# Eight groups of adaLN vectors from TensorE to VectorE, the squares of relu² from VectorE to ScalarE, in a two-layer trunk

### What does this kernel compute?

```python
cs = jax.nn.silu(c)
for l in range(DEPTH):
    mod = (cs @ W['ada_w'][l] + W['ada_b'][l]).reshape(B, N_MOD, D)
    h = modulate(rmsnorm(x, W['norm_mix_g'][l]), mod[:, 0], mod[:, 1])
    out = time_mix(h) if l == 0 else attention(h)
    x = x + mod[:, 2][:, None, :] * out
    h = modulate(rmsnorm(x, W['norm_mlp_g'][l]), mod[:, 3], mod[:, 4])
    x = x + mod[:, 5][:, None, :] * (jnp.square(jax.nn.relu(h @ w1)) @ w2)
```

### What does the change do?

- `m2_0_0` and `m1_0_1` are no longer `mixed`: eight halved groups (their bursts, 32 slots of the stream, eight row copies) are gone, and three halved groups stay in `m1_0_0`.
- 24 strips more, 148: counts per group stand in a table, five in two groups of `o`, in all of `m1_0_1`, `m1_0_2`, `m1_0_3` and in the first group of `m2_0_1` and `m2_0_2`, four elsewhere. With five, passes stand in places (2, 2, 1, 1, 2, 2). Strip counts are constants, so stages with strips are written out group by group instead of looping over groups 1 and 2.
- 16 late rows more, 112 for 28 blocks: ten in an iteration of attention in place of eight, and eight in each group of `wo0` and `wo1` that has rows (before seven, and eight in one).
- The full square of relu moves from VectorE (L1553, L1545) to a second Square on ScalarE.
- `crow` is loaded earlier in `o`, and its sigmoid and product come in group 1.

```diff
-        st.append(Stage(f"m1_0_{c}", 4, 8, mixed=c < 2, epi="relu2", src="A"))
-        st.append(Stage(f"m2_0_{c}", 4, 8, mixed=c < 1, epi="resid", src="B", gate=5))
+        st.append(Stage(f"m1_0_{c}", 4, 8, mixed=c < 1, epi="relu2", src="A"))
+        st.append(Stage(f"m2_0_{c}", 4, 8, epi="resid", src="B", gate=5))
...
-HALF_GROUPS = 3 * 4 - 1
-STRIP_GROUPS = 8 * 4 - 1
+HALF_GROUPS = 4 - 1
+STRIP_COUNTS = {"o": (0, 0, 5, 5), "m1_0_0": (0, 4, 4, 4), "m2_0_0": (4,) * 4, "m1_0_1": (5,) * 4, "m2_0_1": (5, 4, 4, 4),
+                "m1_0_2": (5,) * 4, "m2_0_2": (5, 4, 4, 4), "m1_0_3": (5,) * 4, "m2_0_3": (4,) * 4}
+STRIP_PLACES = {4: (2, 1, 1, 1, 1, 2), 5: (2, 2, 1, 1, 2, 2)}
...
-LATE_ROW_BLOCKS = 24
+LATE_ROW_BLOCKS = 28
...
-ATT_ROWS, LEAD_ROWS = 8, 6
-WO_PLACES = ((2, 1, 1, 1, 1, 1),) * 3, ((2, 2, 1, 1, 1, 1), (2, 1, 1, 1, 1, 1))
+ATT_ROWS, LEAD_ROWS, WO_GROUP_ROWS = 10, 6, 8
+WO_PLACES = (2, 1, 1, 2, 1, 1)
...
-            if s.name in NORM_OF or s.name in ("m1_0_0", "m2_0_0", "m1_1_0", "m2_1_0", "wo0", "m1_1_3"):
+            if s.name in NORM_OF or s.name in ("m1_0_0", "m2_0_0", "m1_1_0", "m2_1_0", "wo0", "m1_1_3") or s.name in STRIP_COUNTS:
...
-                pool.wait_ge(slot_used, BY["o"].q0 + 4 + 3 * i)
+                pool.wait_ge(slot_used, BY["o"].q0 + 2 + 2 * i)
...
                         nc.scalar.activation(bh[:, 4 * it + m, :], work[:, m, :], ACT.Square).then_inc(sqhi_done, 1)
+                        act.wait_ge(sqhi_done, 4 * it + m + 1 + s.hid0)
+                        nc.scalar.activation(work[:, m, :], work[:, m, :], ACT.Square).then_inc(hid_sq, 1)
...
                                              work[:, m % 2, :], ACT.Square).then_inc(sqhi_done, 1)
+                        nc.scalar.activation(work[:, 2 + m % 2, :], work[:, m % 2, :], ACT.Square).then_inc(hid_sq, 1)
...
-                if it == 2 and i < 4:
+                if it == 1 and i < 4:
...
-                        dve.wait_ge(sqhi_done, i + 1)
-                        nc.vector.tensor_tensor(work[:, m, :], work[:, m, :], work[:, m, :], ALU.mult).then_inc(hid_sq, 1)
                         dve.wait_ge(hid_sq, i + 1)
...
-                        dve.wait_ge(bank_free[m], it + (s.free0[m] + 1))
-                        nc.vector.tensor_tensor(work[:, 2 + m % 2, :], work[:, m % 2, :], work[:, m % 2, :],
-                                                ALU.mult).then_inc(hid_sq, 1)
                         dve.wait_ge(hid_sq, 4 * it + (i + 1))
...
-                    if rows is not None and h < 2:
-                        late_rows(rows + 2 * h, 2 - h, late_scratch)
+                    if rows is not None:
+                        late_rows(rows + 2 * h, 2 if h < 2 else 1, late_scratch)
...
-                late_rows(rows + 7, 1, late_scratch)
+                late_rows(rows + 9, 1, late_scratch)
```

More of the change, by code:

```diff
@@ L137, in plan @@
     n = q = ada = gd = hidden = 0
-    strip = -1
     free = [0] * 4
@@ L159, in plan @@
             s.hid0 -= KB
-        if s.name[:3] in ("m1_", "m2_") and s.name[3] == "0":
-            s.strip0 = strip
-            strip += 4
     return st, n, free
@@ L168 @@
 VECTORS = BY["r"].n0 // RAW
-PLAIN = BY["m2_0_1"].n0
-ADA_SLOTS = PLAIN - BY["m2_0_1"].q0
+PLAIN = BY["m2_0_0"].n0
+ADA_SLOTS = PLAIN - BY["m2_0_0"].q0
 HALVED = BY["m1_0_0"].ada0 + 1
-HALF_GROUPS = 3 * 4 - 1
-STRIP_GROUPS = 8 * 4 - 1
+HALF_GROUPS = 4 - 1
+STRIP_COUNTS = {"o": (0, 0, 5, 5), "m1_0_0": (0, 4, 4, 4), "m2_0_0": (4,) * 4, "m1_0_1": (5,) * 4, "m2_0_1": (5, 4, 4, 4),
+                "m1_0_2": (5,) * 4, "m2_0_2": (5, 4, 4, 4), "m1_0_3": (5,) * 4, "m2_0_3": (4,) * 4}
+STRIP_PLACES = {4: (2, 1, 1, 1, 1, 2), 5: (2, 2, 1, 1, 2, 2)}
+STRIPS = sum(sum(z) for z in STRIP_COUNTS.values())
 HALF0 = 4 * HALVED
 STRIP0 = HALF0 + 2 * HALF_GROUPS
-STRIPS = 4 * STRIP_GROUPS
-LATE_ROWS0 = STRIP0 + 2 * STRIP_GROUPS
-LATE_ROW_BLOCKS = 24
+LATE_ROWS0 = STRIP0 + STRIPS // 2
+LATE_ROW_BLOCKS = 28
 LATE_ROWS = 4 * LATE_ROW_BLOCKS
@@ L1374, in strip_sums @@
             def strip_sums(s, it, i):
-                g = s.strip0
-                if i == 0 and s.name == "m1_0_0" and isinstance(it, int):
+                counts = STRIP_COUNTS[s.name]
+                if not counts[it]:
+                    return
+                if s.name == "o" and i == 0:
                     dve.wait_ge(silu_ready, 7)
-                for e in range(sum(STRIP_PLACES[:i]), sum(STRIP_PLACES[:i + 1])):
+                names = list(STRIP_COUNTS)
+                first = sum(sum(STRIP_COUNTS[n]) for n in names[:names.index(s.name)]) + sum(counts[:it])
+                places = STRIP_PLACES[counts[it]]
+                for e in range(2 * first + sum(places[:i]), 2 * first + sum(places[:i + 1])):
                     k, z = e // 2, e % 2
                     if z == 0:
-                        dve.wait_ge(strip_in[k % 2], it * 32 + 16 * (2 * g + k // 2 + 1))
-                        done = 8 * g + e - 1
-                        dve.wait_ge(strip_used, 8 * it + (ROWS_USED + done))
+                        dve.wait_ge(strip_in[k % 2], 16 * (k // 2 + 1))
+                        dve.wait_ge(strip_used, ROWS_USED + e - 1)
                     w = strip[:, k % 2, :].rearrange("p (a t) -> p a t", a=2)
@@ L1408, in wo_rows @@
             def wo_rows(half, it, i):
-                places = WO_PLACES[half]
-                if 0 < it <= len(places):
-                    done = sum(sum(z) for z in places[:it - 1]) + sum(places[it - 1][:i])
-                    late_rows(half * HALF_ROWS + 3 * ATT_ROWS + LEAD_ROWS + done, places[it - 1][i], late_dump if half else late_scratch)
+                if 0 < it <= 3 - half:
+                    done = WO_GROUP_ROWS * (it - 1) + sum(WO_PLACES[:i])
+                    late_rows(half * HALF_ROWS + 3 * ATT_ROWS + LEAD_ROWS + done, WO_PLACES[i], late_dump if half else late_scratch)
             def gate_rows(s, it, i):
@@ L1490, in beside @@
                         gate_blocks(it, i)
-                    if name[:5] in ("m1_0_", "m2_0_"):
+                    if name in STRIP_COUNTS:
                         strip_sums(s, it, i)
-                used = name in UNSCALED or name in AGAIN or name in ("m1_1_3", "wo0", *GATE_STAGES) or name[:5] in ("m1_0_", "m2_0_")
+                used = name in UNSCALED or name in AGAIN or name in ("m1_1_3", "wo0", *GATE_STAGES) or name in STRIP_COUNTS
                 return beside if used else None
```

12 lines of the change are left out of this document (5 added, 7 removed).

### Where does the old version spend its time?

The page is one execution under the profiler, slowest core; times in us unless marked ns, Lnnn a source line. Parts: engine busy times, 40 slices in busy tenths (PEclk is TensorE's granted clock), DMA queues, the critical chain, the costliest instruction groups (busy, mean ns, idle before and its releaser), DMA issues.

```text
span 3179.8 us, 80532 instructions
## 1 busy us (share of the span) xinstructions
PE 3099.7 (97%) x31192; PEld 2933.2 (92%) x31192; DVE 2301.4 (72%) x4445; ACT 1405.9 (44%) x2322; POOL 196.9 (6%) x371
## 2 busy tenths in 40 slices
PE   6999999998999999999999999999999999999998
PEld 3799988877999999999999989998999999999998
DVE  3676777776478978888788888778785566666655
ACT  2333336665355443343344744334455534343442
...
GB/s 394 327 296 294 291 196 21 23 23 126 328 292 288 305 297 270 244 239 251 243 247 248 169 146 150 220 158 150 187 175 165 165 202 203 204 204 207 169 164 117
DMA packets 184093, 667.94 MB, mean 210 GB/s; under 512 B 22646, under 2 KB 22816, under 8 KB 183360
## 3 DMA queue, kind: packets, MB, share of 16 engines
...
## 4 chain that ended last, share of the span: by engine, by line
PE 91%; DMA 3%; DVE 3%; issue 1%; ACT 1%; SPq 0%; DVEq 0%; POOLq 0%; ACTq 0%
PE ps L2384 52%; PE ps L2367 8%; PE ps L2369 7%; PE ps L2368 7%; PE ps L2553 5%; DMA sb_raw<-stream 2%; PE ps L2318 1%; PE ps L2545 1%; DMA sb_late_w<-late 1%; PE ps L2883 1%; PE ps L2884 1%; PE ps L2885 1%; PE ps L2927 1%; PE ps L2926 1%; PE ps L2329 1%
## 5 line engine op out<-in xcount | busy, mean ns | idle before, releaser
L786 ACT ACTIVATE sb_whi<-sb_raw 128x1024 fp32r<-128x1024 f32 x778 | 811.0, 1057 | 1089.7 <-PE ps L2384 674.0
L1278 DVE TENSOR_TENSOR sb_wlo<-sb_raw,sb_whi 128x1024 fp32r<-128x1024 f32 x778 | 943.4, 1222 | 318.2 <-ACT sb_whi L786 315.5
L2384 PE MATMUL ps<-sb_ah,sb_whi 128*128 128x288 f32 (+1 forms) x2776 | 485.4, 297 | 1.2 <-DVE sb_wlo L1278 1.2
L2384 PE MATMUL ps<-sb_al,sb_whi 128*128 128x288 f32 (+1 forms) x2776 | 483.2, 296 | 0.0
L2384 PE MATMUL ps<-sb_ah,sb_wlo 128*128 128x288 f32 (+1 forms) x2776 | 481.1, 295 | 0.0
L2384 PEld LDWEIGHTS ps<-sb_ah,sb_whi 128*128 128x128 f32 x2776 | 408.6, 189 | 5.8 <-issue 3.1
L2384 PEld LDWEIGHTS ps<-sb_al,sb_whi 128*128 128x128 f32 x2776 | 408.0, 189 | 0.0
L2384 PEld LDWEIGHTS ps<-sb_ah,sb_wlo 128*128 128x128 f32 x2776 | 407.2, 188 | 0.0
L2367 PE MATMUL ps<-sb_ah,sb_whi 128*128 128x288 f32 (+1 forms) x952 | 286.5, 301 | 4.1 <-DVE sb_x L1531 3.2
L2369 PE MATMUL ps<-sb_al,sb_whi 128*128 128x288 f32 (+1 forms) x952 | 283.1, 297 | 0.0
L2368 PE MATMUL ps<-sb_ah,sb_wlo 128*128 128x288 f32 (+1 forms) x952 | 282.5, 297 | 0.0
(11 more groups left out here) (366 smaller groups left out, 4797.0 us busy)
## 6 DMA issues: line engine op xcount, KB each, us to landing
sb_raw<-stream SPq DMA_DIRECT2D x1022, 512.0 KB, 4.2
sb_strip<-strips POOLq DMA_DIRECT2D x124, 512.0 KB, 5.0
...
```

The lines of the kernel that those rows point to most:

```text
L786: nc.scalar.activation(whi[:, q % SPL, :], raw[:, n, :], ACT.Copy).then_inc(hi_ready, 1)
L1278: nc.vector.tensor_tensor(wlo[:, q % SPL, :], raw[:, n, :], whi[:, q % SPL, :], ALU.subtract).then_inc(lo_ready, 1)
L2384: ins = mm(PS[:, m, 0:s.wide], w[:, n % SPL, a:a + P], z[:, 2 * p + j, 0:s.wide], start=False, stop=False)
```

### How long did it take before?

| | us |
|---|---|
| median of three runs | 3187.66 |
| lowest, highest | 3185.27, 3188.28 |
| the profiled execution | 3181.33 |
| its span in the profile | 3179.8 |

### What was expected?

TensorE was taken as the bound (busy 97%, 91% of the chain that ended last). Terms -18.5 + 6 + 2 + 5 + 6 + 20 + 3 = +23.5 us gave 3204.8 as profiled, 3211 against the median; range 3178 to 3236.

### Faster or slower?

New time over old: 1.0109, so slower.

The changed kernel takes 3220.81 us (median of four runs, 3215.31 to 3224.37), against 3187.26 for the kernel before in the same session; the ratio is 1.0109, with a 95% interval of 1.0096 to 1.0121. So it is slower by 33.6 us. The profiled execution took 3215.31 us with a span of 3213.8, 34.0 more than the span of before.

The account below looks back on a forecast made before the run.

Parts of the forecast that it names:

- The upper bounds: Whole kernel: every term of the sum at its largest, put at +56 us, or 3244 us.
- TensorE's gain: Eight groups of m2_0_0 and m1_0_1 lose their extra matmuls: 18.5 us booked as saved.
- 2 lost in `m2_0_0`: In m2_0_0 without its bursts, VectorE becomes the bound in the first group: 2 us lost (1 to 4).
- Strips in the MLP: Fourteen MLP groups go to five strips; late landings passed on cost 6 us, bounds 0 and 17.
- even race of landing and strips: MLP groups with five strips: buffers return every 3.84 us a strip, strips are wanted every 3.83, level at the median.
- o: Groups 2 and 3 of o with five strips each: VectorE full, late landings cost 5 us, bounds 0 and 10.
- Squares: Up-product epilogues, layer 1: second Square in line on ScalarE makes the last relu about 0.4 later, 6 us in all.
- Attention: Two more late rows an iteration delay the next queries' splits; six iterations at 3.4 make 20 us, bounds 12 and 25.
- TensorE's queries 3.4 late: Attention iteration: splits start 3.9 us late behind the new rows, so TensorE's query products start 3.4 late.
- the half us of slack: Attention loop: the first split ends half a us before the query products start, taken off each iteration's delay.
- wo: Eighth rows: nothing counted in wo0, where a row of 1.23 fits idle time; 3 us in wo1's group 2 (1 to 5).
- Rival A: Faster: VectorE has room everywhere and attention absorbs its rows, -12.5 us, so 3175; chance 0.14.

### Why was the prediction right?

The forecast was 3211 us with a range from 3178 to 3236 and slower at 0.74; measured are 3220.81. Its sum was 10 us low: attention cost 6.6 more than booked, `wo` 3.4, and 3.6 came in a stretch that it did not have; strips and `o` cost 3.3 less. (The upper bounds add up to +52.5, so 3240, and not to +56; nothing else rests on that.) Point by point:

- **TensorE's gain**, 18.5 with 2 lost in `m2_0_0`. `m2_0_0` and `m1_0_1` are 14.2 us shorter. The window of `m1_0_0` holds the first burst as well; with it (2.4 us by the price of the earlier trace rows) the gain net of the loss is 16.5, as the sum had it. `m2_0_0` alone is 7.2 shorter, where its window's four bursts, three of 2.37 and one of 2.09, would be 9.2: 2.0 lost, as booked. TensorE's waits there for VectorE show 1.35 of them.
- **Strips in the MLP**, 6: the five stages behind gave back 3.9, all of it in `m2_0_1` (1.8) and `m2_0_2` (2.1). The trace has 25.3 us of waits for strips between 1240 and 1700 us, before 19.9, so the even race of landing and strips was read rightly, and most late landings were taken up. What was passed on shows in two groups of the fourteen: TensorE has no wait over 0.1 us in the up products with five strips, and waits 1.1 and 1.5 us for the residual (L1533) behind the first group of `m2_0_1` and of `m2_0_2`. The fit in the Trainium skill, DMA: Bandwidth & Descriptors, Anatomy of one DMA, gives an estimate of 3.2 us for 512 KB; the landings here do not agree, 4.7 at the median before and after.
- **o**, 5: 1.4 us in `o` and `m1_0_0` together, with the burst of 2.4 out, is 3.8. Four other runs with the same layer 0 have 5.6 to 7.7 there, so the profiled execution was a good one, and 5 is within what one execution differs from another. The place is right: with the strips moved away the loss is gone. Of the two reasons the trace speaks for landings that VectorE waited for (6.0 us), and against a limit in bytes (327 GB/s, below the 347 reached before); why they landed late (5.9 us at the median, 4.7 in the MLP) is open.
- **Squares**, 6: 6.2 in layer 1, and nothing of it left with the squares back on VectorE. The last relu is 0.40 us later, as worked out.
- **Attention**, 20: 26.6. Here the working failed in two places, though the mechanism stands. The step "TensorE's queries 3.4 late" named the splits as what they wait for; the trace has the last output product (L2223) ahead of that wait (and the value copies, 1.07 us, in the run with a ninth row between the outputs). And the size of an iteration's loss was 4.4, not 3.4, for the second landing wait was 2.02 and not 1.4, and the half us of slack that was taken off does not show in it: 2 x 1.23 + 2.02 = 4.48. One row makes the same account: behind the embedding it costs 0.7 us, its 1.23 less half a us of slack, and between the outputs 1.9 more, with a landing wait of 1.54.
- **wo**, 3, all of it in `wo1`: 2.1 in `wo0` and 4.3 in `wo1` (6.1 less the 1.7 of the squares in `m1_1_0`). The step that a row of 1.23 "fits where VectorE stands idle" counted the row and not its landing: in the first group with eight rows VectorE waits 2.67 us for one and 1.53 for a later one, 5.8 in all four waits there, where the same group had 4.0 in three waits before.

```profile
2019.94 0.69 DVE L1402 SCALAR_TENSOR_TENSOR sb_work<-sb_late_w,sb_late_c 128x512 f32<-128x512 f32 x1 [2.67 <-DMA sb_late_w<-late]
...
2026.28 0.69 DVE L1402 SCALAR_TENSOR_TENSOR sb_work<-sb_late_w,sb_late_c 128x512 f32<-128x512 f32 x1 [1.53 <-DMA sb_late_w<-late]
```

- **What the sum did not have**: 3.6 us up to `o`, where nothing was changed; of that the first stages have 0.7 less 0.4 for an earlier start. The rest is the recurrence, 3.2 us, and a matter of that execution, not of the change: in the ten other runs the same stretch takes from 4.3 us less to 5.4 more than before.

Rival A asked whether attention absorbs its rows, and it named the right place: with the rows back, the loss of attention and `wo` is gone. The Trainium skill, Perfetto Trace Analysis, Identifying the Most-Contended Engine, has the engine with the highest occupancy optimized first. That was done, and TensorE's part became 16 us shorter; the run did not follow, for the engine that took the work over, busy 72% of the span, set the pace of the stage where it got two more rows an iteration.
